# Attention heads of a decoder layer: order of VectorE's additions and turns, and a two-column reciprocal

### What is the reference?

```python
s = (einsum('bqhd,bkhd->bhqk', qn, k_nope) + einsum('bqhr,bkr->bhqk', qr, k_rope)) * scale
s = where(mask[None, None], s, -inf)
p = softmax(s, axis=-1)
o = einsum('bhqk,bkhd->bqhd', p, v)
# later: h = h + concatenate([y_pool, o], axis=-1) @ w_out, then the FFN (D_FF = 2816)
```

### Which lines change?

VectorE now adds head h-1's halves in round h, ahead of the third low part (before: head h-2's at the start of the round), and divides in the even rounds behind them; the maximum of the next head opens the round. The reciprocal works on two columns, and ScalarE writes it out over 128 columns between the exponential and the third copy. TensorE makes the third attention product ahead of the third turn. The high and low parts of the first head pairs come later (`sums_high` behind head 6, `sums_low` behind all heads).

```diff
@@ -353,6 +353,7 @@
         fac_k = take("fac_k", [P, 2, HEADS])
         neg_max = take("neg_max", [P, HEADS])
         row_sum = take("row_sum", [P, HEADS])
+        inv_s = take("inv_s", [P, HEADS])
         inv_l = take("inv_l", [P, 2, VDIM])
         ss_h = take("ss_h", [P, 2])
         ms_h = take("ms_h", [P, 1])
@@ -450,6 +451,7 @@
         probT_done = sem("probT_done")
         probT_hi_ready = sem("probT_hi_ready")
         probT_lo_ready = sem("probT_lo_ready")
+        inverted = sem("inverted")
         inv_ready = sem("inv_ready")
         inv_done = sem("inv_done")
         pv_done = sem("pv_done")
@@ -968,6 +970,14 @@
                              ps[:, turned_bank(n), 0:3 * P].rearrange("p (t c) -> p t c", t=3), ACT.Copy)\
                     .then_inc(probT_hi_ready, 1)
 
+            def widen_inverse(pair):
+                a.wait_ge(inverted, pair + 1)
+                if pair >= 1:
+
+                    a.wait_ge(inv_done, pair)
+                a.activation(inv_l[:, :, :], inv_s[:, 2 * pair:2 * pair + 2, None].to_broadcast([P, 2, VDIM]),
+                             ACT.Copy).then_inc(inv_ready, 1)
+
             def sums_high(pair):
                 a.wait_ge(o_ready, pair + 1)
                 if pair == 0:
@@ -981,8 +991,10 @@
                 probT_high(h, 1)
                 if h + 1 < HEADS:
                     exponentials(h + 1)
+                if h % 2 == 1:
+                    widen_inverse(h // 2)
                 probT_high(h, 2)
-                if h == 5:
+                if h == 6:
                     sums_high(0)
                     sums_high(1)
                 if h == 7:
@@ -1347,10 +1359,7 @@
 
                 h = slice(2 * pair, 2 * pair + 2)
                 d.wait_ge(exp_done, h.stop)
-                if pair >= 1:
-
-                    d.wait_ge(inv_done, pair)
-                d.reciprocal(inv_l[:, :, :], row_sum[:, h, None].to_broadcast([P, 2, VDIM])).then_inc(inv_ready, 1)
+                d.reciprocal(inv_s[:, h], row_sum[:, h]).then_inc(inverted, 1)
 
             def divide(pair):
 
@@ -1366,22 +1375,19 @@
             take_max(0)
             values_low(8)
             for h in range(HEADS):
-                if h >= 2:
-                    sums(h - 2)
-                if h >= 3 and h % 2 == 1:
-                    divide((h - 3) // 2)
                 if h + 1 < HEADS:
                     take_max(h + 1)
+                probT_low(h, 0)
                 if h % 2 == 1:
                     invert(h // 2)
-                for part in range(3):
-                    probT_low(h, part)
-                if h == 5:
-                    sums_low(0)
-                    sums_low(1)
-                if h == 7:
-                    sums_low(2)
-            sums(HEADS - 2)
+                probT_low(h, 1)
+                if h >= 1:
+                    sums(h - 1)
+                if h >= 2 and h % 2 == 0:
+                    divide((h - 2) // 2)
+                probT_low(h, 2)
+            for pair in range(3):
+                sums_low(pair)
             sums(HEADS - 1)
             divide(3)
             sums_low(3)
@@ -1778,8 +1784,10 @@
                         score(h + 2, part)
                     elif h == HEADS - 1:
                         mix_pooled(2)
-                    if h >= 1:
+                    if h >= 1 and part < 2:
                         attend(h - 1, part)
+                    if h >= 1 and part == 1:
+                        attend(h - 1, 2)
                 if h >= 2 and h % 2 == 0:
                     spread_inverse((h - 2) // 2)
             for part in range(3):
```

### What does the profiler show before the change?

How to read it: one execution, slowest core, us unless ns; L and a number is a source line. 1 busy time by engine, 2 the same in 40 slices (tenths; PEclk the granted TensorE clock), 3 DMA queues, 4 the chain that set the end, 5 groups by cost and what they waited for, 6 DMA issues and landing times.

```text
span 253.9 us, 3554 instructions; the slowest of 8 cores (249.4 to 253.9 us)
## 1 busy us (share of the span) xinstructions
PE 233.0 (92%) x1305; PEld 201.0 (79%) x1305; DVE 199.1 (78%) x294; ACT 169.3 (67%) x231; POOL 61.8 (24%) x63
## 2 busy tenths in 40 slices
PE   6399999999769989989777999999999999999994
PEld 6399999888658887779676887868888888888973
DVE  1558997789979875977877488699996979979792
ACT  2567878867694435588678368797929849567740
POOL 1000051049855673007347077000000000000000
PEclk9869999999997999999997999999999999999999
DMA  5999999535100008099005549999999999999602
GB/s 109 305 308 341 302 331 307 209 99 239 41 0 0 5 0 330 19 289 352 6 0 209 191 173 296 316 324 330 342 334 321 341 348 330 321 345 334 276 1 83
DMA packets 10001, 55.93 MB, mean 220 GB/s; under 512 B 1360, under 2 KB 1616, under 8 KB 4608
## 3 DMA queue, kind: packets, MB, share of 16 engines
q1 hardware_dynamic: 9952, 55.67, 65.6%
q0 software_dynamic: 32, 0.03, 0.1%
HBM read 55.18 MB, written 0.52 MB: 219 GB/s over the span
## 4 chain that ended last, share of the span: by engine, by line
PE 57%; DVE 17%; DMA 12%; ACT 6%; issue 3%; POOL 3%; SPq 0%; ACTq 0%
PE ps L1450 17%; PE ps L1451 16%; PE ps L1452 16%; DMA w_raw<-in_w 8%; DVE w_lo L1068 4%; DMA x_raw<-in_x 3%; DVE neg_max L1326 3%; DVE probT L1334 2%; ACT w_hi L744 2%; PE ps L1727 2%; ACT probT L967 1%; POOL win L667 1%; PE ps L1737 1%; DVE inv_l L1353 1%; ACT prob L957 1%
## 5 line engine op out<-in xcount | busy, mean ns | idle before, releaser
L1068 DVE TENSOR_TENSOR w_lo<-w_raw,w_hi 128x2048 fp32r<-128x2048 f32 x32 | 73.1, 2316 | 8.9 <-ACT w_hi L744 8.9
L744 ACT ACTIVATE w_hi<-w_raw 128x2048 fp32r<-128x2048 f32 (+2 forms) x44 | 73.1, 1690 | 7.9 <-DMA w_raw<-in_w 7.8
L677 POOL TENSOR_TENSOR w_lo<-w_raw,w_hi 128x2048 fp32r<-128x2048 f32 (+1 forms) x7 | 29.4, 4199 | 37.6 <-ACT w_hi L744 37.6
L1450 PE MATMUL ps<-w_hi,gT_hi 128*128 128x512 f32 (+1 forms) x96 | 36.6, 381 | 1.1 <-DVE gT_lo L1398 0.6
L1452 PE MATMUL ps<-w_hi,gT_lo 128*128 128x512 f32 (+1 forms) x96 | 35.9, 374 | 0.0
L1451 PE MATMUL ps<-w_lo,gT_hi 128*128 128x512 f32 (+1 forms) x96 | 35.8, 373 | 0.0
L1450 PEld LDWEIGHTS ps<-w_hi,gT_hi 128*128 128x128 f32 x96 | 18.1, 188 | 4.8 <-DVE w_lo L1068 1.0
L1452 PEld LDWEIGHTS ps<-w_hi,gT_lo 128*128 128x128 f32 x96 | 18.1, 188 | 3.4
L1451 PEld LDWEIGHTS ps<-w_lo,gT_hi 128*128 128x128 f32 x96 | 18.1, 189 | 3.1
L1334 DVE TENSOR_TENSOR probT<-ps,probT 128x384 fp32r<-128x384 f32 x24 | 12.5, 543 | 8.8 <-ACT probT L967 8.6
L1450 PE MATMUL ps<-w_kv_hi,x_hi 128*128 128x288 f32 (+1 forms) x64 | 19.1, 298 | 0.0
(11 more groups left out here) (214 smaller groups left out, 561.1 us busy)
## 6 DMA issues: line engine op xcount, KB each, us to landing
w_raw<-in_w SPq DMA_DIRECT2D x39, 1024.0 KB, 16.2
x_rows<-in_x_rows SPq DMA_DIRECT2D x7, 512.0 KB, 7.9
w_raw<-in_w SPq DMA_DIRECT2D x3, 768.0 KB, 18.2
x_raw<-in_x SPq DMA_DIRECT2D x2, 1024.0 KB, 15.0
w_kv_raw<-in_w_kv SPq DMA_DIRECT2D x2, 576.0 KB, 8.2
x_raw<-in_x SPq DMA_DIRECT2D x1, 1104.0 KB, 22.6
x_raw<-in_x SPq DMA_DIRECT2D x1, 576.0 KB, 8.8
x_raw<-in_x SPq DMA_DIRECT2D x1, 512.0 KB, 11.4
```

The lines of the kernel that those rows point to most:

```text
L677: pool.tensor_tensor(w_lo[s][:, 0:w], w_raw[s][:, 0:w], w_hi[hi_slot(n)][:, 0:w].bitcast(F32), ALU.subtract).then_inc(w_lo_on_pool, 1)
L744: last = a.activation(w_hi[hi_slot(n)][:, c], w_raw[s][:, c], ACT.Copy, scale=gain)
L1068: last = d.tensor_tensor(w_lo[s][:, 0:w], w_raw[s][:, 0:w], w_h[:, 0:w].bitcast(F32), ALU.subtract)
L1450: pe.matmul(out, l_h, r_h, start=first, stop=False)
```

### How long did it take before?

| what | before |
|---|---|
| median of 3 runs (lowest to highest) | 255.52 us (254.36 to 257.79) |
| the profiled execution's own time | 255.96 us |
| its span on the slowest core (core 7) | 253.9 us |
| spans of the 8 cores | 249.4 to 253.9 us |
| granted TensorE clock of the 8 cores | 0.971 (core 7) to 0.993 |
| PE, DVE, ACT, POOL busy | 233.0, 199.1, 169.3, 61.8 us |
| DVE L1341, L1344 (`sums`), one each | 0.42 and 0.29 us, 8 of each |
| DVE L1359 (`divide`), one | 0.29 us |
| DVE L1353 (reciprocal 128x128), one | 0.94 us, 4 of them, 112.1 to 139.8 us |
| DVE L1334 (low part of a turned group), one | 0.54 us, 24 of them |
| ACT L976 (copy 128x128), two together | 0.50 us |
| DMA busy share, 123 to 133 us / 170 to 180 us | 0.01 / 1.00 |

### Faster or slower?

Faster: a run takes 2.7% less time than it did.

| what | before | after |
|---|---|---|
| median (lowest to highest) | 255.05 us (254.36 to 257.79), 4 runs | 248.59 us (248.16 to 248.78), 4 runs |
| ratio after / before, 95% interval | | 0.9733 [0.9695, 0.977] |
| the profiled execution's own time, and its slowest core's span | 255.96 us, 253.9 us (core 7) | 248.16 us, 246.1 us (core 1) |
| spans of the 8 cores | 249.4 to 253.9 us | 244.2 to 246.1 us |
| five rounds: start of the maximum of head 2 to that of head 7 | 24.10 to 24.13 us | 18.65 to 18.67 us |

The change makes the kernel 2.7% faster, 6.5 us. The rows on the five rounds and on the stretch behind them carry it. "Five rounds" is the steady part of the heads, and the same on all eight cores: 5.45 us less, 3.73 us a round where it was 4.82. The stretch behind it is 1.35 us shorter against those five cores that took 17.6 us before, and 0.25 us longer against the other three.

The account below looks back on a forecast made before the run. The prediction took the kernel as bound by a per-head loop across VectorE, ScalarE and TensorE. Five shorter rounds (3.7 us) plus the clock (0.5 us) gave 4.2 us, so 251.3 us, range 249.3 to 254.6.

Parts of the forecast that it names:

- The main cause: In the heads loop, additions (0.42 + 0.29 us) and division (0.29 us) go into VectorE's wait before the third low part.
- The step that failed: In the changed heads loop, ScalarE becomes the limit: 3.9 us with gaps, 4.05 us a round including the widening.
- five rounds give 3.7 us: Heads loop: each round falls from 4.81 to 4.05 us, 0.75 less, so five rounds save 3.7 us.
- The clock: Near 136 us a clock of 0.76 follows idle TensorE; a shorter idle time should return about 0.5 us.
- The passage through the FFN: Behind the heads, the buffer-held weight stream (about 152 to 237 us) moves earlier by the same amount, passing the gain on.
- The way to a slower kernel: In the heads, VectorE waits at the additions for the third attention product; rounds grow 0.2 us each, kernel takes 256.5 us.

### Why the prediction fell short of the gain

The forecast was 251.3 us in a range of 249.3 to 254.6 us, a gain of 4.2 us; the kernel took 248.59 us against 255.05 us, a gain of 6.5 us that lies outside the range.

**The main cause** was named rightly: the forecast had VectorE's additions and division moved off the path that every head goes through. Before, VectorE added an earlier head's halves and divided between the third low part and the next row maximum, on the path that every head goes through. The change moved this work to where VectorE had waited for the third copy, which ScalarE makes behind the exponential. With the additions and the division alone put back behind the third low part, five rounds of the heads took 22.08 us against 18.67 us; with the low parts of the head pairs kept clear of GpSimd's work besides, that kernel took 251.41 us. So 3.4 us of the 5.45 us that the rounds lost are this move. It works only together with the earlier third attention product on TensorE: with that product alone put back, VectorE waited 0.85 us for it and the rounds took 22.08 us too. Both kernels with one of the two moves undone took far more than these 3.4 us, 256.75 and 255.04 us, because their delay pushed three short VectorE subtractions beside a long one of GpSimd, which cost 3.6 and 3.5 us behind the heads. The first of the two lost some 1.7 us more than that; seven of its eight cores also fell to half clock behind the first residual addition. 251.41 us is the number without either, 2.8 us above the changed kernel, with four runs between 250.46 and 252.58 us.

**The narrow reciprocal** brings the next part. Alone on the old orders it took the rounds from 24.12 to 22.44 us; taken out of the changed kernel, the rounds grew from 18.67 to 20.0 us and the kernel took 249.40 us. The rest, 0.36 us, is the difference between 22.44 us and the 22.08 us of the kernel that has all but the hidden additions; only the round of head 5 differs by much, 4.75 against 4.34 us, and it is the one out of which two low parts of head pairs (0.48 us) were moved; no run moved these alone. 1.68, 0.36 and 3.41 us make the 5.45 us. The shares depend on the order in which the parts are taken: the new orders alone gave 4.1 us, and the narrow reciprocal 1.35 us on top of them.

**The step that failed** is the limit of the new round and its length: "ScalarE becomes the limit: three copies at 0.49, exponential 1.13, read 0.19, half a weight split 1.05, 3.9 us with gaps", with 0.25 us for the widening, 4.05 us on average. Measured were 3.73 us on average, 3.58 to 3.65 us with the widening and 3.88 to 3.97 us without it, counted from maximum to maximum on VectorE. The miss is in the three rounds with the widening, forecast at 4.15 us.

First, ScalarE needs less than its durations add up to. In the changed kernel the starts in a round with the widening are apart by 1.03, 0.09, 0.20, 0.37, 0.95 and 0.94 us (for the two copies together), 3.58 us, where the durations give 4.12 us. The Trainium skill, page "ScalarE: Activation LUTs", section "What ACT_TABLE_LOAD costs", says that ACTIVATEs that follow directly on each other overlap by about 93 ns; the trace agrees, with a copy of 0.48 us followed 0.37 us after its start.

Second, the limit that is left is TensorE. The forecast had set it aside as busy for about 3.7 us of a round and waiting. In the chain of waits of the changed kernel TensorE's instructions follow each other without a gap from 109.6 to 127.3 us, through four of the five rounds:

```profile
114.59 0.33 PE ps L1733 x3
...
117.04 0.22 PE ps L1752 x2
...
118.42 0.33 PE ps L1733 x3
...
122.04 0.33 PE ps L1733 x3
```

The round without the spread of the inverse (L1752) takes 3.62 us, the one with it 3.83 us, 3.73 us on average, which is what the five rounds measured. The forecast also had the rounds without the widening as the shorter ones, and they are the longer ones. The two products of the spread, 0.22 us, fall into them, and the division on VectorE waits 0.26 us for these products. The timeline of the changed kernel:

```profile
117.37 0.29 DVE L1368 TENSOR_TENSOR o<-ps,o 128x128 f32<-128x128 f32 x1 [0.26 <-PE ps L1752]
```

ScalarE is close behind TensorE. One more copy of 128x224 on it, 0.28 us in each round with the widening and 0.84 us in all, made the five rounds 0.55 us longer, and the kernel took 249.03 us. The term that was mis-sized is "five rounds give 3.7 us" (0.76 us a round, 4.81 less 4.05, would give 3.8 us); it measured 5.45 us.

**The clock** was the second term that came out too small. I gave it 0.5 us. Before, five of the eight cores fell to half clock behind the heads, and needed 17.6 us from the last maximum to the first residual addition, where the other three needed 16.0 us. The windows of the slowest core before, one microsecond each, around that fall (window, length, PE, PEld, DVE, ACT, POOL busy, PEclk, DMA share, GB/s):

```profile
135.00:136.00 1.00, 0.01 (x1) 0.00 (x0) 0.97 (x2) 0.52 (x2) 1.00 (x1) 1.00 0.14 33
136.00:137.00 1.00, 0.14 (x1) 0.14 (x2) 1.00 (x3) 0.62 (x1) 1.00 (x1) 1.00 0.93 360
137.00:138.00 1.00, 1.00 (x6) 0.93 (x6) 0.27 (x1) 0.88 (x3) 1.00 (x1) 0.50 1.13 328
...
140.00:141.00 1.00, 1.00 (x5) 0.79 (x4) 1.00 (x2) 0.00 (x0) 0.00 (x0) 0.80 1.04 442
```

TensorE stands nearly idle for two windows, and the clock goes to 0.50, that is 1.2 GHz. After the change TensorE's longest wait there is 0.36 us, no core falls, and all need 16.25 us. With the reciprocal alone narrowed the idle time stayed at 1.9 us, and two cores still fell. The time is that of the slowest core, so the most that this can return is the difference to the slow five, 1.35 us. 5.45 us and about 1 us of that make the 6.5 us. How much of the 1 us is the clock and how much the spread of the cores' ends was not measured by a run of its own.

**The passage through the FFN** came as forecast, that the weight stream moves forward with the heads and lets the gain through: on core 0 the stream runs out in the window from 232 to 234 us before and in that from 228 to 230 us after (DMA share 0.41 and 0.46), 4 us earlier, where the first residual addition is 4.4 us earlier, and the 101 us behind that addition did not grow. That buffers hold the stream back was not tested by a run of its own.

**The way to a slower kernel** that I named, VectorE waiting at the additions for the third product, did not come because the product was moved too. With it left in its place the wait came, 0.85 us in a round, but even then the five rounds took 22.08 us against 24.12 us before, so they did not grow as the forecast had it; it was the collision with GpSimd behind the heads, 3.5 us, that brought this kernel to 255.04 us.

### What carries over to other kernels?

Where an engine works in order, look for the instruction that releases the next round, and put everything that nobody waits for into that engine's wait in front of it; then check that the operands of what was moved are ready there, on every engine that makes them. For the length of a full round, work out for every engine, TensorE included, what its instructions take when they follow each other directly, by their starts in a timeline and not by their durations. The longest of these is the least that the round can take; a chain of waits across the engines can make it longer. Look at all cores: the clock that the slowest core lost can be a fifth of the gain.

### What did the runs show of the hardware?

A VectorE subtraction of two SBUF tensors (128x128, 0.28 us) that meets GpSimd's subtraction (4.6 us) is held until this ends. Three of them took 5.07 us where GpSimd began 0.06 us behind the first, and one took 2.57 us in the changed kernel itself (140.64 to 143.21 us, GpSimd to 143.06 us). The VectorE instructions that read one or both operands from PSUM were not held: while GpSimd worked, in the kernel with the third product back in its place, three ran at their usual length ahead of the subtractions that were held:

```profile
141.85 0.42 DVE L1353 TENSOR_REDUCE o<-ps 64x128 f32<-64x256 f32 x1 [2.73 <-PE ps L1743]
142.30 0.29 DVE L1356 TENSOR_TENSOR o<-ps,o 64x128 f32<-64x128 f32 x1
142.62 0.56 DVE L1346 TENSOR_TENSOR probT<-ps,probT 128x384 fp32r<-128x384 f32 x1
143.10 3.85 DVE L1372 TENSOR_TENSOR ya_lo<-o,ya_hi 128x128 fp32r<-128x128 f32 x3
```

GpSimd's instruction ran from 141.84 to 146.39 us there. The Trainium skill, page "SBUF — State Buffer", section "Who interferes with whom", says that a VectorE instruction with two SBUF inputs contends with a GpSimd instruction that reads SBUF; the trace agrees. With the subtractions moved ahead of GpSimd's the stretch fell from 19.86 to 16.27 us. The changed kernel has its own three subtractions only 0.02 us clear of it (0.69 us from 137.72, GpSimd from 138.43 us), so an order that delays them a little runs into it, as two of the kernels tried here did for 3.5 and 3.6 us.

Half clock is not certain after the same idle time. At the point behind the heads TensorE was idle for 1.85 us on all eight cores before, and five fell; with the reciprocal alone narrowed it was idle for 1.9 us on all eight, and two fell. In the six kernels with the new orders, where the longest wait there was 0.36 to 1.25 us, no core fell at that point. With the additions behind the third low part, TensorE waited 1.9 us for the residual addition and 0.41 to 0.75 us soon after, and seven of eight cores fell there; with the third product back in its place the same two waits were 0.8 and 0.74 us, and none fell.
